# Turned expert rows in wide turns spread over a token mixer, and weights put as running sums

### What is the reference?

```python
def token_mixer(h, ...):
    proj = h @ w_in                       # attention q,k,v; delta-net q,k,v; z; gates
    ...                                   # 12 heads of dilated attention, 16 heads of gated delta rule
    return (sigmoid(ga) * y_attn + sigmoid(gd) * y_delta) @ w_mix_out

def peer_ffn(h, w_query, sub_keys, expert_down, expert_up):   # per token t, 8 heads, 16384 experts
    q = (xb @ w_query).reshape(tb, 8, 2, 64)
    s = einsum('thpd,hpnd->thpn', q, sub_keys)                # 2 x 128 scores per head
    half_s, half_i = top_k(s, 16)
    ...                                                       # 16 x 16 candidates, best 16: idx, gw
    u = take(expert_down, idx); act = gelu(einsum('thkd,td->thk', u, xb))
    vv = take(expert_up, idx)
    return einsum('thk,thkd->td', gw * act, vv)
```

### What was edited?

Each chunk is turned by two transposes of 128x1024 (before: eight of 128x256) into one output tile, and stored by four stores of 256 KB with rows of 2 KB (before: eight of 128 KB with rows of 1 KB). VectorE waits for stores once per chunk; in the delta net two output tiles alternate. The chunks are dealt out anew: 39 in attention, 15 beside the gates, 4 in head 0, 5 in each of heads 1 to 10 and 4 in each of heads 11 to 15 (before: 38, 10, 10, 7 in each of heads 1 to 10, none later). The heads' outputs no longer stay in `R1`; each is stored to a new `y_d` and read back once. Weight loads are issued one unit further ahead. The puts write instead of adding: VectorE adds to a head's weights those of earlier heads with the same expert. VectorE makes the low halves of 2 of each head's 8 query-stage units and of 60 later ones (before: none and 54). Of the 384 puts 140 (before 84) are dealt to the query stage; early dot products go from 9 to 4 per head.

```diff
-TURN_A = 2 * 38
-TURN_G = 2 * 10
-TURN_0 = 2 * 10
-TURN_H = 14
-LAST_TURN = 10
+TURN_A = 39
+TURN_G = 15
+TURN_0 = 4
+MANY, FEW = 5, 4
+MANY_HEADS = 10
-PER_DOTS = 9
-EARLY_DOTS = 6
-LOW_FROM, LOW_TO = B_REST + 8, B_REST + 62
-Q_PUTS = 84
+PER_DOTS = 4
+EARLY_DOTS = 4
+LOW_FROM, LOW_TO = B_REST + 6, B_REST + 66
+QUERY_LOWS = 4, 7
+Q_PUTS = 140
...
             def put_unit(n):
...
-                return LOW_FROM - 1 + (n - Q_PUTS) * n_busy / (TD * P - Q_PUTS)
+                return U_Q + (n - Q_PUTS) * (LOW_TO - 1 - U_Q) / (TD * P - Q_PUTS)
...
-                for b in range(4):
-                    sp.wait_ge(t_done, q * 4 + (b + 1))
+                for b in range(4):
+                    sp.wait_ge(t_done, scaled(c, 2, 1, 2))
...
-                    sp.dma_start(dst.rearrange("j (a g r) -> g a j r", a=4, g=2)[f], turn_out[e][b][:, :]
-                                 ).then_inc(t_out[b], 16)
+                    sp.dma_start(dst.rearrange("j (a r) -> a j r", a=4), out_tile(c)[:, b, :]
+                                 ).then_inc(t_out[odd(c)], 16)
...
             for u in range(B_DN + 4):
-                load((u + 2) // 2, u % 2)
+                load_unit(u + 3)
...
+                sp.wait_ge(d_done, h + ONE)
+                if isinstance(h, int):
+                    sp.dma_start(y_d[:, h - 1, :], yrow[(h - 1) % 2][:, :]).then_inc(s_kept, 16)
...
                 pool.indirect_dma_start(each_g, bass.IndirectOffsetOnAxis(ap=at_g[:, t, at:at + 1], axis=0),
-                                        GW[:, t, at:at + 1], None, compute_op=ALU.add).then_inc(g_put[t], 16)
+                                        ex[:, t, at:at + 1], None).then_inc(g_put[t], 16)
...
-                while k < P and gather_unit(k) <= h / 2 - 1.7:
+                while k < P and gather_unit(k) <= h / 2 - 0.6:
...
-            def turn(q, c, f):
-
-                e = 0 if isinstance(q, int) and q < TURN_A else 1
-                dve.wait_ge(t_in[f], c * 16 + 16)
-                for b in range(4):
-                    if not isinstance(q, int) or q:
-                        dve.wait_ge(t_out[b], q * 16)
-                    v.transpose(turn_out[e][b][:, :].rearrange("p (k r) -> p k r", r=32),
-                                turn_in[e][f][:, :].rearrange("p (k b r) -> p k b r", b=4, r=32)[:, :, b, :]
-                                ).then_inc(t_done, 1)
+            def turn(c, f):
+
+                e = 0 if isinstance(c, int) and c < TURN_A else 1
+                single = isinstance(c, int) and c < TURN_A + TURN_G
+                out = turn_out[e] if single else turn_out[1 if odd(c) else 2]
+                dve.wait_ge(t_in[f], scaled(c, 16, 1, 16))
+                if f == 0 and single and c:
+                    dve.wait_ge(t_out[1 - c % 2], ((c - 1) // 2 + 1) * 64)
+                if f == 0 and not single:
+                    dve.wait_ge(t_out[odd(c)], scaled(c, 64, 2, 0))
+                v.transpose(out[:, :, f * HALF // 4:(f + 1) * HALF // 4].rearrange("p b (k r) -> p k b r", r=32),
+                            turn_in[e][f][:, :].rearrange("p (k b r) -> p k b r", b=4, r=32)).then_inc(t_done, 1)
...
+            def low_unit(u):
+
+                for b in range(2):
+                    rest_low(2 * u + b)
...
             def weigh(h):
...
+                for t in range(TD):
+                    step(v.tensor_tensor(pairs, expert[:, t, of_head].unsqueeze(2).to_broadcast([P, TOPK, before]),
+                                         expert[:, t, 0:before].unsqueeze(1).to_broadcast([P, TOPK, before]), ALU.is_equal))
+                    step.sync()
+                    step(v.tensor_tensor(pairs, pairs, GW[:, t, 0:before].unsqueeze(1).to_broadcast([P, TOPK, before]),
+                                         ALU.mult))
+                    step.sync()
+                    step(v.tensor_reduce(prior[:, t, :], pairs, AX.X, ALU.add))
+                    step.sync()
+                v.tensor_tensor(ex[:, 0:TD, of_head], GW[:, 0:TD, of_head], prior[:, :, :], ALU.add).then_inc(q_w, 1)
```

More of the change, by code:

```diff
@@ L202, in hybrid_block @@
         qk = [[place(f"qk{p}{j}", [P, T], F32, r2 + (p * 6 + j) * T * 4) for j in range(6)] for p in range(2)]
-        vraw = [place(f"vraw{s}", [P, T], F32, r2 + (12 + s) * T * 4) for s in range(2)]
+        vraw = [place(f"vraw{s}", [P, T], F32, where) for s, where in enumerate((tail + 6 * T * 4, r1 + 15 * T * 4))]
         YA = place("YA", [P, AH, T], F32, r1)
@@ L210, in hybrid_block @@
         swapped = [place(f"swapped{s}", [32, T], F32, tail + (4 + s) * T * 4) for s in range(2)]
-        turn_in = [[place(f"turn_in{e}{f}", [P, HALF], F32, (tail, r1 + 12 * T * 4)[e] + f * HALF * 4) for f in range(2)]
+        turn_in = [[place(f"turn_in{e}{f}", [P, HALF], F32, (tail, r1 + 8 * T * 4)[e] + f * HALF * 4) for f in range(2)]
                    for e in range(2)]
-        turn_out = [[place(f"turn_out{e}{b}", [P, HALF // 4], F32, (r2 + 14 * T * 4, r1 + 10 * T * 4)[e] + b * HALF)
-                     for b in range(4)] for e in range(2)]
+        turn_out = [place(f"turn_out{o}", [P, 4, T], F32, where) for o, where in enumerate(
+            (r2 + 12 * T * 4, r1 + 12 * T * 4, r1 + 4 * T * 4))]
+        yrow = [place(f"yrow{s}", [P, T], F32, r1 + s * T * 4) for s in range(2)]
         spots = [r2 + n * T * 4 for n in range(16)] + [tail + n * T * 4 for n in range(7)]
@@ L245, in hybrid_block @@
         parts = [place(f"parts{e}", [P, TT * TOPK], F32, r2 + 256 + e * 256) for e in range(2)]
-        expert = place("expert", [P, TT, TOPK], F32, r2 + 768)
+        prior = place("prior", [P, TD, TOPK], F32, r2 + 768)
+        expert = place("expert", [P, TT, P], F32, r2 + T * 4)
+        same = place("same", [P, TOPK * P], F32, r2 + 7 * T * 4)
         GW = place("GW", [P, TT, P], F32, r2 + 2 * T * 4)
@@ L337, in hybrid_block @@
         t_in = [sem(f"t_in{f}") for f in range(2)]
-        t_out = [sem(f"t_out{b}") for b in range(4)]
+        t_out = [sem(f"t_out{o}") for o in range(2)]
+        s_kept = sem("s_kept")
         t_done = sem("t_done")
@@ L372, in group_of_mac @@
             return m + (k - first_mac[m] + 1) / macs_of[m]
-        lows_by_dve = range(2 * LOW_FROM, 2 * LOW_TO)
+        query_lows = [h * (1 + PER_Q) + n for h in range(PH) for n in QUERY_LOWS]
+        lows_by_dve = [2 * u + b for u in query_lows + list(range(LOW_FROM, LOW_TO)) for b in range(2)]
         n_busy = LOW_TO - LOW_FROM
         query_dots = (PH - 1) * PER_DOTS
-        rest_dots = [2 if n % 8 == 4 else 1 for n in range(n_busy)]
         left = P - query_dots - EARLY_DOTS
-        rest_dots = [max(0, min(c, left - sum(rest_dots[:n]))) for n, c in enumerate(rest_dots)]
+        rest_dots = [left * (n + 1) // (n_busy - 1) - left * n // (n_busy - 1) for n in range(n_busy - 1)] + [0]
         assert sum(rest_dots) == left
@@ L397, in put_unit, with turned, scaled, odd @@
                 return 20 + n * (U_Q - 20) / Q_PUTS
-            return LOW_FROM - 1 + (n - Q_PUTS) * n_busy / (TD * P - Q_PUTS)
+            return U_Q + (n - Q_PUTS) * (LOW_TO - 1 - U_Q) / (TD * P - Q_PUTS)
         def drows_on(r):
             return len(range(r, P, DBUF)) if r < DBUF else 0
-        def half_turn(q):
-            return q, q // 2, q % 2
+        def turned(c):
+            return c if isinstance(c, int) else c[0] * c[1] + c[2]
+        def scaled(c, num, den, more):
+            if isinstance(c, int):
+                return c // den * num + more
+            return c[0] * (c[1] // den * num) + (c[2] // den * num + more)
+        def odd(c):
+            return (c if isinstance(c, int) else c[2]) % 2
+        def next_unit(c):
+            return c + 1 if isinstance(c, int) else (c[0], c[1], c[2] + 1)
+        def turns_of(n, j):
+            return range(*((0, 2), (2, 5), (5, 8), (8, 10))[j] if n == MANY else (2 * j, 2 * j + 2))
         def late_slot(n):
@@ L476, in load_ada, with turn_load @@
                                  ).then_inc(arow_full[n % 2], 16)
-            def turn_load(q, c, f):
-                e = 0 if isinstance(q, int) and q < TURN_A else 1
-                if not isinstance(q, int) or q >= 2:
-                    sp.wait_ge(t_done, q * 4 - 4)
-                if isinstance(q, int) and q == 0:
+            def turn_load(c, f):
+                e = 0 if isinstance(c, int) and c < TURN_A else 1
+                if isinstance(c, int) and c == 0:
                     sp.wait_ge(s_h, KT)
-                if isinstance(q, int) and q == TURN_A:
+                else:
+                    sp.wait_ge(t_done, scaled(c, 2, 1, f - 1))
+                if isinstance(c, int) and c == TURN_A:
                     sp.wait_ge(s_pv, 4 * AH)
@@ L490, in turn_load, with out_tile, turn_store, half_turned @@
                 else:
-                    src = stream[bass.ds(c + (S_DOWN - 2 * PH), 1), :, cols].rearrange("a p n -> (a p) n")
+                    src = stream[bass.ds(scaled(c, 1, 1, S_DOWN - 2 * PH), 1), :, cols].rearrange("a p n -> (a p) n")
```

(194 more changed lines are left out.)

45 lines of the change are left out of this document (23 added, 22 removed).

### What did one profiled run look like?

The page is one execution under the profiler, slowest core; times in us unless marked ns, Lnnn a source line. Parts: engine busy times, 40 slices in busy tenths (PEclk is TensorE's granted clock), DMA queues, the critical chain, the costliest instruction groups (busy, mean ns, idle before and its releaser), DMA issues.

```text
span 5832.7 us, 68313 instructions
## 1 busy us (share of the span) xinstructions
PE 4858.2 (83%) x24602; PEld 4338.4 (74%) x24602; DVE 2834.6 (49%) x4941; ACT 1654.2 (28%) x2209; POOL 2709.1 (46%) x1264
## 2 busy tenths in 40 slices
PE   4788897466666766999999899999787799999998
PEld 2566675355555555788788699889676799999997
DVE  6333322344444444442454658785333236666664
ACT  3122221122222222443222333333121233333333
POOL 1222232111111111222344469998888867767764
PEclk7988898778878888999999999999898899999999
DMA  8455555555555555322776467778777668888884
GB/s 312 156 189 195 192 180 181 176 183 186 181 179 179 187 178 180 107 87 90 255 252 249 148 236 245 249 246 260 187 212 188 171 240 308 316 302 315 316 307 163
DMA packets 472529, 1236.86 MB, mean 212 GB/s; under 512 B 86352, under 2 KB 283088, under 8 KB 415216
## 3 DMA queue, kind: packets, MB, share of 16 engines
q1 hardware_dynamic: 301712, 830.56, 41.5%
q0 software_dynamic: 92160, 268.67, 14.4%
q10 hardware_dynamic: 78432, 135.16, 6.6%
HBM read 1035.28 MB, written 197.39 MB: 211 GB/s over the span
## 4 chain that ended last, share of the span: by engine, by line
issue 44%; PE 30%; POOL 21%; DMA 3%; DVE 1%; ACT 1%; POOLq 0%; ACTq 0%; SPq 0%; DVEq 0%
POOL G_d L648 10%; PE bank L1093 6%; PE bank L1095 6%; PE bank L1094 6%; POOL lo L600 5%; POOL lo L610 4%; PE bank L689 2%; PE bank L691 2%; PE bank L693 2%; POOL drow L623 2%; DMA half<-ada_late 2%; PE bank L1006 1%; PE bank L1010 1%; PE bank L1008 1%; PE bank L703 0%
## 5 line engine op out<-in xcount | busy, mean ns | idle before, releaser
L600 POOL TENSOR_TENSOR lo<-raw,hi 128x2048 fp32r<-128x2048 f32 x168 | 771.1, 4590 | 2414.7 <-ACT hi L1152 2414.7
L610 POOL TENSOR_TENSOR lo<-raw,hi 128x1024 fp32r<-128x1024 f32 x420 | 1058.7, 2532 | 414.4 <-ACT hi L1463 412.0
L689 PE MATMUL bank<-xh,hi 128*128 128x512 f32 x2336 | 1025.4, 439 | 72.4 <-POOL lo L600 45.8
L1818 DVE STREAM_TRANSPOSE turn_out<-turn_in 128x256 f32<-128x256 f32 x1024 | 440.5, 439 | 1067.8 <-DMA rows_d<-turn_out 1067.5
L691 PE MATMUL bank<-xl,hi 128*128 128x512 f32 x2336 | 952.4, 408 | 0.0
L693 PE MATMUL bank<-xh,lo 128*128 128x512 f32 x2336 | 949.5, 406 | 0.0
L1006 PE MATMUL bank<-xh,hi 128*128 128x384 f32 (+1 forms) x2176 | 762.9, 351 | 192.2 <-DVE lo L2217 133.0
L1463 ACT ACTIVATE hi<-raw 128x1024 fp32r<-128x1024 f32 x528 | 546.3, 1057 | 1157.2 <-PE bank L1010 808.5
L1008 PE MATMUL bank<-xl,hi 128*128 128x384 f32 (+1 forms) x2176 | 752.1, 346 | 0.0
L1010 PE MATMUL bank<-xh,lo 128*128 128x384 f32 (+1 forms) x2176 | 751.9, 346 | 0.0
L1093 PE MATMUL bank<-CH,hi 128*128 128x384 f32 x2048 | 692.6, 338 | 5.3 <-POOL lo L610 3.8
(11 more groups left out here) (313 smaller groups left out, 6661.1 us busy)
## 6 DMA issues: line engine op xcount, KB each, us to landing
raw<-stream SPq DMA_DIRECT2D x528, 512.0 KB, 4.8
raw<-stream SPq DMA_DIRECT2D x168, 1024.0 KB, 8.5
turn_in<-stream SPq DMA_DIRECT2D x256, 512.0 KB, 7.1
rows_d<-turn_out SPq DMA_DIRECT2D x1024, 128.0 KB
half<-ada_late SPq DMA_DIRECT2D x128, 512.0 KB, 4.5
arow<-stream SPq DMA_DIRECT2D x32, 1024.0 KB, 5.7
G_d<-dn_zero ACTq DMA_DIRECT2D x16, 1536.0 KB, 7.2
act_d<-etile ACTq DMA_DIRECT2D x128, 192.0 KB, 2.6
```

The lines of the kernel that those rows point to most:

```text
L600: nc.gpsimd.tensor_tensor(lo[s][:, :], raw[s][:, :], hi[s][:, :].bitcast(F32), ALU.subtract).then_inc(raw_used[s], 1)
L610: nc.gpsimd.tensor_tensor(lo_h[slot], raw_h[h % 4], hi_h[slot].bitcast(F32), ALU.subtract).then_inc(f_lo[h % 4], 1)
L689: nc.tensor.matmul(out, hi[slot][:, w], at_k(x[0], k), start=(k == 0), stop=False, skip_group_check=True)
```

### How long did it take before?

| | before |
|---|---|
| median of 3 runs | 5841.53 us (5837.51 to 5847.75) |
| profiled execution, its time / span | 5835.11 / 5832.7 us |
| busy: PE, PEld, DVE, ACT, POOL | 4858.2, 4338.4, 2834.6, 1654.2, 2709.1 us |
| mean granted TensorE clock | 0.913 of full speed |
| HBM read / written | 1035.28 / 197.39 MB |
| DVE transposes of the turns (L1818) | 1024, 440.5 us, mean 439 ns |
| stores to rows_d | 1024 of 128 KB |

### Faster or slower?

New time over old: 0.9171, so faster.

The changed kernel takes 5356.58 us, median of 4 runs (5352.04 to 5363.86), against 5840.59 us before (5837.51 to 5847.75): ratio 0.9171, 95% interval 0.9155 to 0.9187. That is 484 us less. The profiled execution spans 5357.9 us, with a mean granted TensorE clock of 0.946 (0.913 before).

The account below looks back on a forecast made before the run. The prediction took the serial chain transpose, store, next transpose to bound the delta net, and POOL the second stage. It summed 5841 - 367 - 70 - 90 + 15 - 75 = 5254 us and predicted 5255 us, range 5100 to 5470.

Parts of the forecast that it names:

- main mechanism: Delta net: the serial chain transpose, store, next transpose is the limit, not bandwidth; VectorE stands 966 us on stores of `turn_out`.
- Delta net: expected -437 us: Delta net: at 18.5 us per weight unit, heads 1 to 15 give minus 367 us; head 0, with fewer turns, saves about 70.
- Attention and gates: expected -75 us: Attention goes from 16.7 to 14.2 us per unit, minus 90 us; five more turned units beside the gates give back 15.
- Expert layer: expected -75 us: Expert layer: VectorE takes over 44 low halves, 122 us of POOL; PE needs 1160 us for 136 units, so about 75 gained.
- The case for a slower kernel: Delta net: a 1.8 us transpose inside the chain keeps all heads at 28.6 us per unit, 6080 us; slower 0.03.

### Why was the prediction right, and where it missed?

The prediction was 5255 us with a range of 5100 to 5470; 5357 us were measured. Direction and main mechanism held; one term had the wrong sign, and another was a third of what was measured. That the total came within 102 us is in part luck: attention came out 194 us longer than forecast and the expert layer 151 us shorter, and the two nearly cancel.

**The main cause.** The 484 us come from two places. In the delta net, the wait for stores no longer stops VectorE: 1593 us became 1210. With a second output tile a turn waits for stores issued two chunks earlier, and no wait for a store is left there; with that tile alone taken away the kernel took 5804.81 us, 448 us more than the changed kernel, and this stage 1657 us. In the expert layer POOL (GpSimd) was the limit, 1446 us became 1220: the puts were 41% of the chain that ended last there, and after the change the matmuls are 87% of it. With the puts adding again 160 us came back (5516.47 us). Attention with its gates became 119 us longer, and that is taken off these gains.

**Delta net: expected -437 us, measured -383.** The step was that bandwidth isn't the limit but the serial chain of transpose, store and next transpose, and that PE then runs near the 16.7 us per weight unit of the stretch without turns; 18.5 us per unit were taken, 19.2 measured in mid stage, which is some 42 of the missing 54 us over 60 units. The traffic confirms the reading: DMA moved 181 GB/s before, 210 after, and 154 with one tile. The granted clock, as a share of full speed, went with it: 0.81 before, 0.95 after, 0.83 with one tile; PE was idle about a third of the stretch at the two lower values and 11% at the higher one. With the second tile in place the dealing counts too: at 6 and 2 chunks per head instead of 5 and 4 the kernel took 5449.68 us, 93 us more. Wide transposes, even dealing and loads one unit ahead all stayed in the run with one tile, whose stage took 1657 us, longer than before; so they gave nothing together without the tile. What each is worth by itself, no run shows.

**Attention and gates: expected -75 us, measured +119.** This is the step that failed: one store wait per turned unit, instead of eight, was to bring attention from 16.7 us per weight unit to 14.2, with 12.2 us of PE's work in it. No row stood behind the 14.2; 18.2 us were measured. Attention has one output tile, so this one wait is for the whole round trip of the megabyte just written. Up to the delta net VectorE had 53 such waits, 758 us in all, where the old kernel had 371 with 530 us, and the softmax that PE needs stands behind them in VectorE's order. With the stores reading another tile, so that a turn waited only for the chunk before last, the delta net began at 1000 us, 196 us earlier and 77 us earlier than in the old kernel, which is the size that had been forecast (14.8 us per unit); the kernel took 5179.55 us. The same bytes were loaded and stored there, so the wait, and not the queue's traffic, made this stage longer. How much of the 119 us belongs to the six chunks more that are turned in this stage, no run separates. The Trainium skill, DMA: Bandwidth & Descriptors, section "Anatomy of one DMA — SWDGE (gpsimd) path", says of a DMA issued from GpSimd that its fixed cost is mostly the receipt of its last write, and can be surprisingly long towards HBM. By its fit for one such DMA, an estimate, 2.1 MB would take 6.8 us. Here two loads and four stores of that size in all, issued from SyncE, took 15.4 us from the first store's issue to the release, and the measurement decides.

**Expert layer: expected -75 us, measured -226.** POOL as the limit was right. The term took a put at the 1.62 us of the old trace, as if the plain put cost POOL the same as the adding one. It takes 1.10 us, and this alone is 159 us of the stage. The other 67 us are near the 75 that had been forecast from moving 44 low halves off POOL, but no run isolates them. The 75 did not follow from its own terms either: in a stage of 1446 us, PE's bound of 1160 us leaves 286 us of room, more than the 122 us of these low halves. The stage came down to 1220 us. The same bytes go through POOL's queue in 49,152 packets instead of 92,160, and adding again brings back exactly 92,160. The Trainium skill says in DMA: Bandwidth & Descriptors, section "SWDGE vs HWDGE vs iDMA", that the descriptors of DMAs issued from GpSimd are computed by software on its cores; a time of POOL that grows with the packets agrees with that, though no run separates the two.

**The other side.** The case for a slower kernel was a 1.8 us transpose in one piece inside the delta chain. It was to hold every head at the old pace of 28.6 us per weight unit, and 19.2 us were measured. The transpose takes 1.23 us; no run isolates what it costs.

### What carries over to other kernels?

Count for each wait not how often it occurs but how old the work is that it waits for: in attention 371 waits on older stores took 530 us, and 53 on the store just issued took 758 us. In the delta net a second output tile was worth 448 us, and the merged transposes and the even dealing together were worth nothing without it. Where an in-order engine serves both a copy pipeline and the main chain, see that its wait is not for the newest transfer. Before carrying an instruction's duration over to the new kernel, ask whether the change alters its kind: a put that adds took POOL 1.69 us, and one that writes 1.10.

### What did the runs show of the hardware?

- An indirect put of 128 elements costs POOL 1.69 us (mean) when it adds and 1.10 us when it writes, with the same offsets and source tile, and 384 of them make 43,008 packets more when they add.
- VectorE transposed 128x1024 float32 in 1.23 us in one instruction, and in 4 x 0.44 = 1.76 us as four of 128x256; over the kernel 440.5 us became 310.7.
- In one stage, with the same transfers per unit, DMA moved 171 GB/s when VectorE waited for the newest store and 207 GB/s when it did not.
